# Second block of a two-block model: the sliding heads' score bias on TensorE, part of ScalarE's work on VectorE, and other steps without gate products

**Profile.** The page is one execution under the profiler, slowest core; times in us unless marked ns, Lnnn a source line. Parts: engine busy times, 40 slices in busy tenths (PEclk is TensorE's granted clock), DMA queues, the critical chain, the costliest instruction groups (busy, mean ns, idle before and its releaser), DMA issues.

```text
span 2183.1 us, 33814 instructions
## 1 busy us (share of the span) xinstructions
PE 2104.9 (96%) x13294; PEld 1841.8 (84%) x13294; DVE 1542.9 (71%) x2633; ACT 1105.6 (51%) x1765; POOL 184.5 (8%) x102
## 2 busy tenths in 40 slices
PE   7997999999999999789999899999999999999999
PEld 6886789888888888578889678999999999888887
DVE  5667785676676667866666676899889995555555
ACT  5554633265555555555555775544544444444443
POOL 0000003300010000110003003243000000000000
PEclk9998999899999999789999899999999999999999
DMA  6666221256655665226666325545544445556654
GB/s 196 192 187 200 88 87 60 76 177 192 186 180 175 192 185 187 69 92 195 187 193 202 108 97 184 172 158 184 175 146 146 145 143 185 193 193 193 193 193 155
DMA packets 97629, 352.52 MB, mean 161 GB/s; under 512 B 10896, under 2 KB 12688, under 8 KB 97088
## 3 DMA queue, kind: packets, MB, share of 16 engines
q1 hardware_dynamic: 97472, 350.36, 50.2%
HBM read 349.26 MB, written 1.05 MB: 160 GB/s over the span
## 4 chain that ended last, share of the span: by engine, by line
PE 86%; DVE 8%; ACT 3%; issue 1%; POOL 1%; DMA 0%; SPq 0%; ACTq 0%; DVEq 0%
PE psum L262 18%; PE psum L264 18%; PE psum L263 18%; PE psum L306 15%; PE psum L305 6%; PE psum L2640 2%; DVE tile_low L204 2%; PE psum L867 1%; PE psum L309 1%; POOL small L1682 1%; PE psum L1064 1%; PE psum L348 1%; ACT tile_high L192 1%; PE psum L944 1%; DVE peer_active L2847 0%
## 5 line engine op out<-in xcount | busy, mean ns | idle before, releaser
L204 DVE TENSOR_TENSOR tile_low<-raw_tiles,tile_high 128x1024 fp32r<-128x1024 f32 x598 | 740.2, 1240 | 373.1 <-ACT tile_high L192 367.4
L192 ACT ACTIVATE tile_high<-raw_tiles 128x1024 fp32r<-128x1024 f32 x642 | 677.1, 1056 | 411.0 <-PE psum L264 408.1
L306 PE MATMUL psum<-hT,tile_high 128*128 128x512 f32 x1408 | 493.4, 395 | 4.9 <-issue 4.9
L305 PE MATMUL psum<-hT,tile_low 128*128 128x256 f32 x1232 | 344.0, 279 | 0.0
L262 PE MATMUL psum<-hT,tile_high 128*128 128x256 f32 x1152 | 333.0, 289 | 2.3 <-DVE tile_low L204 2.3
L263 PE MATMUL psum<-hT,tile_high 128*128 128x256 f32 x1152 | 326.3, 283 | 0.0
L264 PE MATMUL psum<-hT,tile_low 128*128 128x256 f32 x1152 | 326.1, 283 | 0.0
L262 PE MATMUL psum<-tile_high,hT 128*128 128x512 f32 (+1 forms) x816 | 322.7, 395 | 2.8 <-DVE hT L1442 1.0
L263 PE MATMUL psum<-tile_low,hT 128*128 128x512 f32 (+1 forms) x816 | 319.0, 391 | 0.0
L264 PE MATMUL psum<-tile_high,hT 128*128 128x512 f32 (+1 forms) x816 | 318.9, 391 | 0.0
L306 PEld LDWEIGHTS psum<-hT,tile_high 128*128 128x128 f32 x1408 | 258.3, 188 | 54.2 <-issue 5.3
(11 more groups left out here) (362 smaller groups left out, 2661.7 us busy)
## 6 DMA issues: line engine op xcount, KB each, us to landing
raw_tiles<-ffn_in_dram SPq DMA_DIRECT2D x176, 512.0 KB, 3.7
raw_tiles<-peer_u_dram SPq DMA_DIRECT2D x128, 512.0 KB, 3.3
raw_tiles<-peer_v_dram SPq DMA_DIRECT2D x128, 512.0 KB, 4.3
raw_tiles<-ffn_out_dram SPq DMA_DIRECT2D x88, 512.0 KB, 3.6
raw_tiles<-w_kv_dram SPq DMA_DIRECT2D x16, 512.0 KB, 3.3
raw_tiles<-in_gates_dram SPq DMA_DIRECT2D x16, 512.0 KB, 3.3
raw_tiles<-peer_q_dram SPq DMA_DIRECT2D x16, 512.0 KB, 3.5
raw_tiles<-w_k_dram SPq DMA_DIRECT2D x8, 512.0 KB, 3.7
```

The costliest lines, as they stand in the source:

```text
L192: scalar.activation(k.high[:, n % SLOTS, :], k.raw[:, n % RAW_SLOTS, :], ACT.Copy).then_inc(*k.tile_high_made.mark(n))
L204: vector.tensor_tensor(k.low[:, n % SLOTS, :], k.raw[:, n % RAW_SLOTS, :], k.high[:, n % SLOTS, :].bitcast(F32), ALU.subtract).then_inc(*k ...
L305: k.tensor.matmul(ps[:, 0:T], low[:, c, :], both[:, c, 0, :], start=False, stop=False, skip_group_check=True)
L306: ins = k.tensor.matmul(ps, high[:, c, :], both[:, c, :, :], start=(c == 0), stop=(c == KC - 1), skip_group_check=True)
```

**Old kernel.**

| | before |
|---|---|
| time, median of 3 runs | 2191.51 us (2184.03 to 2191.94) |
| the profiled execution's own time | 2184.41 us |
| its span | 2183.1 us |
| PE busy in the span | 2104.9 us (96%) |
| DVE busy | 1542.9 us (71%) |
| ACT busy | 1105.6 us (51%) |
| mean granted TensorE clock | 0.977 |

**Reference program.**

```python
# sliding heads: 8 query heads, 2 key heads, 64 wide
logits = q @ k.T * 64 ** -0.5 - slopes * dist            # slopes = 2 ** -(1..8)
logits = where(in_window, logits, NEG_INF)
probs = softmax(concat([logits, sink]))[..., :-1]
y_a = probs @ v_a
# stick heads: 8 heads, 64 wide
z = q @ k.T * 64 ** -0.5
log_beta, log_keep = log_sigmoid(z), where(before, log_sigmoid(-z), 0.0)
suffix = cumsum(log_keep, reverse=True) - log_keep
y_b = where(before, exp(log_beta + suffix), 0.0) @ v_b
gates = sigmoid(gate_logits + gate_bias)                  # 2 x 1024 wide
merged = gates[0] * (y_a @ w_up_swa) + gates[1] * (y_b @ w_up_sb)
x = x + merged @ w_out
```

**Modification.** PE adds the sliding heads' bias: a matrix with a slope on its diagonal, times the masked distances, both in bfloat16, accumulates into the scores' bank ahead of the scores' own product. VectorE takes only the maximum, out of PSUM, and ScalarE's exponential reads PSUM; the bank of window scores is thus given free by ScalarE's exponential. For a stick unit VectorE makes minus the absolute value (the minimum of z and -z), and ScalarE does two functions in place of three. VectorE scales and takes out the windows' values. Steps 5, 9 and 13 go without gate products in place of 3, 8 and 13. Eight diagonal matrices and a copy of the distances are made once, before the units.

```diff
-GATE_STEPS = [step for step in range(19) if step not in (3, 8, 13)]
+GATE_STEPS = [step for step in range(19) if step not in (5, 9, 13)]
@@ tensor_mix2, scores
-        ps = [bank(k, ("scores2", n, h), k.scores_out, (2, n, h)) for h in range(2)]
+        ps = [bank(k, ("scores2", n, h), *((k.scores_out, (2, n, h)) if stick else (k.softened, (2, n)))) for h in range(2)]
+        for h in range(0 if stick else 2):
+            tensor.matmul(ps[h][:, 0:keys], r["slopes"][:, 2 * c + h, :], r["distance"][:, qb * P:qb * P + keys], start=True,
+                          stop=False)
...
-            ins = tensor.matmul(ps[h][:, 0:keys], qT[rows, c, block(qb)], kT[rows, chunk, 0:keys], start=True, stop=True)
+            ins = tensor.matmul(ps[h][:, 0:keys], qT[rows, c, block(qb)], kT[rows, chunk, 0:keys], start=stick, stop=True)
@@ scalar_mix2
         scalar.activation(st[:, 2:4], st[:, 2:4], ACT.Exp)
+        if n >= 4:
+            scalar.wait_ge(*k.weights_turned.at((2, n - 4)))
         for h in range(2):
-            ins = scalar.activation(s[:, h, :], s[:, h, :], ACT.Exp, bias=st[:, h:h + 1], accum_out=st[:, 4 + h:5 + h])
+            ins = scalar.activation(s[:, h, :], result(k, ("scores2", n, h))[:, 0:s.shape[2]], ACT.Exp, bias=st[:, h:h + 1],
+                                    accum_out=st[:, 4 + h:5 + h])
...
-        scalar.activation(e, z, ACT.Abs).then_inc(*done.mark())
-        scalar.wait_ge(*done.now())
-        scalar.activation(e, e, ACT.Exp, scale=-1.0).then_inc(*done.mark())
+        scalar.wait_ge(*k.scores_out.at((2, n, "far")))
+        scalar.activation(e, e, ACT.Exp).then_inc(*done.mark())
...
-        scalar.wait_ge(*k.window_made.at(n))
-        for h in range(2):
-            ins = scalar.activation(to[:, h * HD:(h + 1) * HD], ps[:, h * HD:(h + 1) * HD], ACT.Copy,
-                                    scale=r["stat"](n)[:, 4 + h:5 + h])
-        ins.then_inc(*k.attended.mark((2, n)))
@@ vector_mix2
+    for head in range(8):
+        vector.tensor_scalar(r["slopes"][:, head, :], k.ident, 2.0 ** -(head + 1), None, ALU.mult)
...
+    vector.tensor_copy(r["distance"][:, :], r["window"]).then_inc(*k.distance_made.mark("window"))
@@ scored_window
-        if n >= 4:
-            vector.wait_ge(*k.weights_turned.at((2, n - 4)))
         for h in range(2):
-            slope = 2.0 ** (-8.0 * (2 * c + h + 1) / 8)
-            vector.scalar_tensor_tensor(out=s[:, h, :], in0=r["window"][:, qb * P:qb * P + keys], scalar=slope,
-                                        in1=result(k, ("scores2", n, h))[:, 0:keys], op0=ALU.mult, op1=ALU.add).then_inc(
-                                            *done.mark((2, n, h)))
-        vector.wait_ge(*done.now())
-        vector.tensor_reduce(st[:, 0:2], s, AX.X, ALU.max).then_inc(*done.mark())
+            ins = vector.tensor_reduce(st[:, h:h + 1], result(k, ("scores2", n, h))[:, 0:keys], AX.X, ALU.max)
+        ins.then_inc(*done.mark())
@@ copy_stick
+        vector.wait_ge(*k.scores_out.now())
+        vector.scalar_tensor_tensor(out=mix2_area(k, n, 1), in0=z, scalar=-1.0, in1=z, op0=ALU.mult, op1=ALU.min).then_inc(
+            *k.scores_out.mark((2, n, "far")))
@@ new in vector_mix2, called five steps after the unit's own
+    def window_out(n):
+        c, qb, stick = MIX2_UNITS[n]
+        vector.wait_ge(*k.values_done.at((2, n)))
+        vector.wait_ge(*k.window_made.at(n))
+        vector.tensor_tensor(by_head(r["ya"][:, qb, 2 * c * HD:(2 * c + 2) * HD]), by_head(result(k, ("values2", n))[:, 0:P]),
+                             spread(r["stat"](n)[:, 4:6], HD), ALU.mult).then_inc(*k.window_attended.mark((2, n)))
```

More of the change, by code:

```diff
@@ L2119, in tensor_mix2 @@
     use_banks(k, range(2, 8))
+    tensor.wait_ge(*k.distance_made.at("window"))
     tensor.wait_ge(*k.qa_made.at(1))
@@ L2146, in values @@
         v = r["v_b"] if stick else r["kv_a"]
-        ps = bank(k, ("values2", n), k.attended, (2, n))
+        ps = bank(k, ("values2", n), k.attended if stick else k.window_attended, (2, n))
         tensor.wait_ge(*(k.turned_out if stick else k.window_turned_out).at((2, n)))
@@ L2170, in tensor_mix2, with turn_y @@
     last_stick, last_window = (max(n for n in range(units) if MIX2_UNITS[n][2] == stick) for stick in (True, False))
-    def turn_y(name, last):
+    def turn_y(name, attended, last):
         for tb in range(TB):
             ps = bank(k, (name, tb), k.y2_low_made, (name, tb))
-            tensor.wait_ge(*k.attended.at((2, last)))
+            tensor.wait_ge(*attended.at((2, last)))
             turn(k, ps, r[name][:, tb, :]).then_inc(*k.y2_turned.mark((name, tb)))
@@ L2192, in tensor_mix2 @@
         if step == STICKS_OUT:
-            turn_y("yb", last_stick)
+            turn_y("yb", k.attended, last_stick)
         if step in GATE_STEPS:
@@ L2201, in tensor_mix2 @@
     tensor_tokens(k, "up_sb", r["y2"]["yb"], k.merged_made, ready("yb"), chunks=4,
-                  after={0: lambda: turn_y("ya", last_window)})
+                  after={0: lambda: turn_y("ya", k.window_attended, last_window)})
     tensor_tokens(k, "up_swa", r["y2"]["ya"], k.merged_made, ready("ya"), chunks=4)
@@ L2244, in soften_window @@
         scalar.activation(st[:, 2:4], st[:, 2:4], ACT.Exp)
+        if n >= 4:
+            scalar.wait_ge(*k.weights_turned.at((2, n - 4)))
         for h in range(2):
-            ins = scalar.activation(s[:, h, :], s[:, h, :], ACT.Exp, bias=st[:, h:h + 1], accum_out=st[:, 4 + h:5 + h])
+            ins = scalar.activation(s[:, h, :], result(k, ("scores2", n, h))[:, 0:s.shape[2]], ACT.Exp, bias=st[:, h:h + 1],
+                                    accum_out=st[:, 4 + h:5 + h])
         ins.then_inc(*k.softened.mark((2, n)))
     def soften_stick(n):
-        z, e, done = mix2_area(k, n, 0), mix2_area(k, n, 1), k.stick_logs
-        scalar.wait_ge(*k.scores_out.at((2, n, 1)))
-        scalar.activation(e, z, ACT.Abs).then_inc(*done.mark())
-        scalar.wait_ge(*done.now())
-        scalar.activation(e, e, ACT.Exp, scale=-1.0).then_inc(*done.mark())
+        e, done = mix2_area(k, n, 1), k.stick_logs
+        scalar.wait_ge(*k.scores_out.at((2, n, "far")))
+        scalar.activation(e, e, ACT.Exp).then_inc(*done.mark())
         scalar.wait_ge(*done.now())
@@ L2274, in take_out @@
         scalar.wait_ge(*k.values_done.at((2, n)))
[L2275 to L2278, removed]
-        scalar.wait_ge(*k.window_made.at(n))
-        for h in range(2):
-            ins = scalar.activation(to[:, h * HD:(h + 1) * HD], ps[:, h * HD:(h + 1) * HD], ACT.Copy,
-                                    scale=r["stat"](n)[:, 4 + h:5 + h])
-        ins.then_inc(*k.attended.mark((2, n)))
+        scalar.activation(r["yb"][:, qb, 2 * c * HD:(2 * c + 2) * HD], result(k, ("values2", n))[:, 0:P], ACT.Copy).then_inc(
+            *k.attended.mark((2, n)))
     def sigmoid(g, tb):
@@ L2303, in scalar_mix2 @@
             stick = MIX2_UNITS[n][2]
-            if late == (6 if stick else 5):
+            if late == 6 and stick:
                 take_out(n)
@@ L2383, in scored_window @@
         keys = (qb + 1) * P
-        s, st, done = mix2_area(k, n), r["stat"](n), k.scores_out
+        st, done = r["stat"](n), k.scores_out
         sink = r["sinks"][:, 2 * c:2 * c + 2]
         vector.wait_ge(*k.scores_done.at((2, n)))
-        if n >= 4:
-            vector.wait_ge(*k.weights_turned.at((2, n - 4)))
         for h in range(2):
-            slope = 2.0 ** (-8.0 * (2 * c + h + 1) / 8)
-            vector.scalar_tensor_tensor(out=s[:, h, :], in0=r["window"][:, qb * P:qb * P + keys], scalar=slope,
-                                        in1=result(k, ("scores2", n, h))[:, 0:keys], op0=ALU.mult, op1=ALU.add).then_inc(
-                                            *done.mark((2, n, h)))
-        vector.wait_ge(*done.now())
-        vector.tensor_reduce(st[:, 0:2], s, AX.X, ALU.max).then_inc(*done.mark())
+            ins = vector.tensor_reduce(st[:, h:h + 1], result(k, ("scores2", n, h))[:, 0:keys], AX.X, ALU.max)
+        ins.then_inc(*done.mark())
         vector.wait_ge(*done.now())
@@ L2457, in vector_mix2 @@
     units = len(MIX2_UNITS)
-    for step in range(units + 4):
+    for step in range(units + 5):
         if step in BIASED_STEPS[0:3]:
@@ L2465, in vector_mix2 @@
             stick = MIX2_UNITS[n][2]
+            if late == 5 and not stick:
+                window_out(n)
             if late == 4 and not stick:
@@ L3106, in rooms @@
          ya_split=([P, 2, 4, T], F32R)).close()
-    room("mix2", arena=([P, 15, UNIT], F32), masks=([P, 9 * P], F32)).close()
+    room("mix2", arena=([P, 15, UNIT], F32), masks=([P, 9 * P], F32), distance=([P, 3 * P], BF16),
+         slopes=([P, 8, P], BF16)).close()
     whole = room("peer", picked=([P, 2 + PARTS, T], BF16), numbers=([P, KEYS * LOT], BF16))
@@ L3222, in program @@
     k.lam_steps = signal("lam_steps")
+    k.distance_made = signal("distance_made")
     k.lam_exp = signal("lam_exp")
@@ L3249, in program @@
```

(1 more changed line is left out.)

**Estimate beforehand.** Only PE's 12.1 us idle in the 93 us stage of 16 units, and the clock, could be won. Hole 4, ACT 3, clock 1, less PE's 2: net 6 us off 2191.5, giving 2185 us, range 2175 to 2195.

**Outcome.** New time over old: 1.0023, so close to no change.

The changed kernel takes 2195.23 us (median of 16 runs, 2189.8 to 2198.45); the kernel before took 2190.6 us in 16 runs of the same measurement (2184.03 to 2194.52). The ratio is 1.0023, 95% interval 1.0012 to 1.0034: slower by about 5 us, a small loss that is clear of the noise. The profiled execution after took 2190.35 us with a span of 2189.0 us, 5.9 us more than the one of before. Both lie at the fast end of their kernel's runs.

What follows compares the result with a forecast made beforehand.

Steps and rivals of the forecast that it cites:

- A window's score bank is now freed by ACT's exponential: Stage of 16 units: bank freed about one step later than by DVE, PE's values wait; with dearer products, 2197 us.
- The hole gives back 4 us: Early stretch, 1220 to 1229 us: step 3 with gate products fills most of PE's 4.9 us hole, giving back 4 us.
- Less ACT in the chain 3 us: Stage of 16 units: absolute values and windows' take-outs, 8.2 of ACT's 73 us, leave ACT; gain 3 us.
- The clock 1 us: Stage of 16 units: PE's granted clock, 0.91 on average, falls with idle PE; gain 1 us, at most about 8.
- PE pays 2 us: Stage of 16 units: 16 added bfloat16 bias products cost PE an estimated 2 us, at most 7 us.
- 2.5 us more: DVE in the stage: loses 4.9 us of biasing, gains passes, take-outs and dearer maxima; about 2.5 us more on 68, no limit.

**Why the prediction was wrong.**

Forecast were 2185 us (2175 to 2195) and a small gain of 6 us; measured were 2195.23 us and a loss of 0.23%. The time lies just above the range, and the sign is wrong. The loss is within the 0.5% for which the prediction had a chance of 0.74.

**The main cause.** The bank of a window unit's scores is no longer freed by VectorE's first pass but by ScalarE's exponential, which stands far behind in ScalarE's list. At one place, where it had waited 0.43 us for VectorE, TensorE waited 6.07 us for the exponential. With VectorE copying those scores out and freeing the bank again, and all else as in the changed kernel, the stage took 91.7 us in place of 98.1 and the kernel 2188.85 us (0.9991 of before, 0.9978 to 1.0004, where the changed kernel had 1.0012 to 1.0034). With the gateless steps of before, the same edit took the stage from 99.4 to 89.8 us and the kernel from 2197.46 to 2182.55 us. That edit also makes the exponential read the copy, gives VectorE more to do, and moves to VectorE a wait for an older unit's turned weights, which ended none of ScalarE's idle time. That the release is what counts rests on the trace, where the products start within 0.3 us of the exponential's end, and wait 0.27 us for the copy once that frees the bank.

**"A window's score bank is now freed by ACT's exponential ... at 1 us for each of eight windows ... 2197 us."** This was named as the strongest way to the other side, and is what happened. The step that failed is the sum, which held nothing for it: the release of the bank was at 0 us, and putting it back was worth 6.4 us. The sum counted what engines no longer do and not what a later reader does to a rotation of six banks. The price of 8 us is near, but by luck: the trace has waits of 6.07, 2.03 and 0.36 us, not eight of 1 us, the one of 2.03 us is hardly new, and the long one falls on the next unit's scores and not on values two steps on. The rows gave a hint and no price: ACT was busy 8.9 of 9 us in the early stretch, so what it frees there may come late.

**"The hole gives back 4 us."** The hole at step 3 went from 4.92 to 1.93 us, 3.0 back. But the new gateless steps had a price that the sum left out. With the gateless steps moved alone in the kernel before, the hole shrank by 2.0 us, yet the stage stayed at 91.9 us, as 26 gate products in place of 17 ran at the lower clock, 0.2 us each; the kernel took 0.9989 of before (0.9977 to 1.0). With VectorE freeing the banks and all the moved work in place, the kernel with the old gateless steps was the faster one, 2182.55 against 2188.85 us, with 15 products at the lower clock against 34. So the choice of steps 5, 9 and 13 seems to have spent most of what the rest of the change could win. That rests on one pair of medians whose intervals meet at 0.9978, and on single traces.

**"Less ACT in the chain 3 us."** Not refuted. With the absolute values and take-outs alone moved to VectorE, the kernel took 0.9986 of before (0.9973 to 0.9999), a gain of 0.2 to 5.9 us; in the one trace the stage went from 92.0 to 91.1 us. ACT was relieved, from 72.3 to 66.3 us, and the hole at step 3 shrank by 0.9 us.

**"The clock 1 us" given back.** The sign was wrong. The granted clock of the stage fell from 0.91 to 0.86; 22 more gate products at the lower level cost 4.4 us, the largest single term of the 6.1 us by which the stage grew. The prediction took the clock to follow the sum of idle time, but that rose by only 1.3 us. The long wait is not the whole reason: with the bank freed by VectorE again it was gone, and 34 products still ran at the lower clock. In three pairs of kernels that differ in the gateless steps alone, steps 5, 9 and 13 had 26, 34 and 39 such products, steps 3, 8 and 13 had 17, 15 and 31. Why is open.

**"PE pays 2 us" for the bias products, "2.5 us more" for VectorE.** Right in size as work: 2.1 us by start times for TensorE, and the moved passes at 558 and 283 ns each. VectorE's busy time in the stage rose by 1.5 us, and it was no limit.

**What to carry to other kernels.**

When a pass moves to another engine, ask first who frees the buffer now and how far behind that engine's list is, and only then what the pass costs. In a rotation of few PSUM banks a reader that is a step late stops TensorE whole; twelve products of filler work ahead of the place shortened the wait only from 6.07 to 5.63 us. Do not take a smaller sum of waits for a better clock: count the products at the lower level too. And where a change has several parts, run it with each part put back: here the change took 2182.55 us, 0.9964 of before, once VectorE freed the bank and the gateless steps were the old ones, where the whole change lost.

**What the runs showed of the hardware.**

Gate products of 512 columns started 0.43 us apart at a granted clock of 0.50 and 0.23 us apart at full clock, the spacing changing from one to the other within one or two products; behind the wait of 6.07 us all twelve products of the step ran at the lower one. The Trainium skill, page "TensorE: Matmul & The Clock Gate", section "A second HAM failure mode: psum-queue depth-cycling", says that short idles between groups while PSUM banks are cycled make the clock swing between its two levels. The trace agrees: 39 of 192 gate products at the lower level after, 17 before, in a stage where PE is busy 87% of the time.

How much clock a given order of work costs was not to be foreseen from the waits' sum: the kernel with the least waiting (8.2 us, the changed one with the copy) had 34 products at the lower clock, and one with 11.0 us of waits had 15 and was faster. Nor does the loss grow with the length of a wait: behind waits of 1.35 and 0.73 us 9 products ran low, behind the one of 6.07 us 10 (by the count of 0.60 to 0.63 us, which leaves out the first product and the last of a low stretch). Why the clock fell behind some waits of 1 to 2 us and not behind others stays open.
